# Gate computation of a linear recurrence in three pieces between weight-panel splits, and a one-panel shift in layer 1

**Profiler page.** How to read it: one execution, slowest core, us unless ns; L and a number is a source line. 1 busy time by engine, 2 the same in 40 slices (tenths; PEclk the granted TensorE clock), 3 DMA queues, 4 the chain that set the end, 5 groups by cost and what they waited for, 6 DMA issues and landing times.

```text
span 2562.0 us, 34882 instructions
## 1 busy us (share of the span) xinstructions
PE 2412.2 (94%) x13745; PEld 2039.6 (80%) x13745; DVE 1799.2 (70%) x1711; ACT 1374.0 (54%) x1357; POOL 31.5 (1%) x25
## 2 busy tenths in 40 slices
PE   6898999998998699999999999999979998999998
PEld 6898899988898588888888888888847864568967
DVE  5764655556754688888888888888875645557684
ACT  5463555546472476767676767676742220333362
POOL 0100000000100000000000000000010000000000
PEclk9999999998999899999999999999999998799999
DMA  6233566653333398989898989898931210025400
GB/s 244 83 139 142 184 245 246 246 196 116 115 135 146 119 375 329 375 329 376 329 375 330 374 330 375 329 375 330 373 125 52 97 66 0 1 68 105 108 1 17
DMA packets 81646, 531.70 MB, mean 208 GB/s; under 512 B 16919, under 2 KB 17080, under 8 KB 17336
## 3 DMA queue, kind: packets, MB, share of 16 engines
q1 hardware_dynamic: 80560, 525.21, 55.5%
q10 hardware_dynamic: 968, 4.78, 0.5%
HBM read 528.90 MB, written 1.05 MB: 207 GB/s over the span
## 4 chain that ended last, share of the span: by engine, by line
PE 83%; DVE 10%; ACT 4%; issue 2%; DMA 0%; ACTq 0%; DVEq 0%; SPq 0%
PE ps L419 80%; PE ps L1146 1%; ACT arena L1215 1%; ACT B_high L1215 1%; PE ps L861 1%; DVE ring_low L1842 1%; DVE arena L1949 1%; DVE arena L1956 1%; DVE arena L1966 1%; ACT L1215 0%; ACT P_high L1215 0%; DVE arena L1941 0%; DVE hT L1806 0%; DMA cst<-consts 0%; DVE rstd L1800 0%
## 5 line engine op out<-in xcount | busy, mean ns | idle before, releaser
L2174 DVE TENSOR_TENSOR ring_low<-ring,M_high 128x2048 fp32r<-128x2048 f32 x336 | 760.8, 2289 | 123.9 <-ACT M_high L1215 112.2
L1215 ACT ACTIVATE M_high<-ring 128x2048 fp32r<-128x2048 f32 x336 | 631.8, 1909 | 3.4 <-DMA ring<-panels 2.9
L419 PE MATMUL ps<-M_high,xe_parts 128*128 128x512 f32 x1792 | 599.4, 397 | 2.4 <-DVE xe_parts L2185 2.4
L419 PEld LDWEIGHTS ps<-M_high,xe_parts 128*128 128x128 f32 x1792 | 336.5, 188 | 70.2 <-DVE xe_parts L2185 2.6
L419 PE MATMUL ps<-ring_low,xe_parts 128*128 128x512 f32 x896 | 349.8, 390 | 0.0
L2046 DVE TENSOR_TENSOR W_low<-ring,W_high 128x2048 fp32r<-128x2048 f32 x66 | 149.9, 2290 | 101.8 <-ACT W_high L1215 101.7
L419 PE MATMUL ps<-h_parts,B_high 128*128 128x256 f32 x1024 | 194.0, 291 | 20.3 <-DVE ring_low L1842 12.4
L1215 ACT ACTIVATE arena<-ps 128x256 f32<-128x256 f32 (+3 forms) x243 | 115.9, 477 | 177.5 <-PE ps L419 148.0
L419 PE MATMUL ps<-h_parts,ring_low 128*128 128x256 f32 x704 | 204.1, 290 | 0.0
L419 PEld LDWEIGHTS ps<-ring_low,xe_parts 128*128 128x128 f32 x896 | 168.6, 188 | 32.3
L419 PEld LDWEIGHTS ps<-h_parts,B_high 128*128 128x128 f32 x1024 | 165.4, 199 | 22.4 <-DVE ring_low L1842 13.1
(11 more groups left out here) (270 smaller groups left out, 4478.8 us busy)
## 6 DMA issues: line engine op xcount, KB each, us to landing
ring<-panels SPq DMA_DIRECT2D x496, 1024.0 KB, 4.8
arena<-rpb SPq DMA_DIRECT2D x32, 64.0 KB, 8.2
cst<-consts SPq DMA_DIRECT2D x1, 1760.5 KB, 8.5
xT<-x SPq DMA_DIRECT2D x1, 1024.0 KB, 4.8
cT<-ctx ACTq DMA_DIRECT2D x1, 1024.0 KB, 7.7
arena<-dft ACTq DMA_DIRECT2D x1, 1024.0 KB, 9.4
y<-xT ACTq DMA_DIRECT2D x1, 1024.0 KB, 3.9
proj<-w ACTq DMA_DIRECT2D x1, 512.0 KB, 6.2
```

Source lines behind the costliest of these rows:

```text
L419: return nc.tensor.matmul(o, w, m, start=start, stop=stop, skip_group_check=skip)
L1215: return nc.scalar.activation(o, i, fn, **kw)
L2174: V.tensor_tensor(wide_low(q, 0, PW), ring[:, (q % RING) * PW:(q % RING + 1) * PW], moe_high(q, 0, PW).bitcast(F32), ALU.subtract).then_in ...
```

**Old kernel.**

| what | value |
|---|---|
| median of 3 runs | 2561.75 us |
| profiled execution: time, span | 2563.84 us, 2562.0 us |
| mean granted TensorE clock | 0.969 |
| busy: PE, DVE, ACT | 2412.2, 1799.2, 1374.0 us |
| layer 1: ScalarE's copies of panels 1 and 2 start | 587.75 and 593.51 us |
| layer 1, 590 to 612 us: PE busy, granted clock | 20.75 us, 1.00 |
| layer 1, 612 to 632 us: PE busy, granted clock | 9.93 us, 0.66 |
| layer 1, 632 to 656 us: PE busy, granted clock | 20.42 us, 0.95 |
| layer 1, 720 to 760 us: PE busy, granted clock | 40.00 us, 1.00 |

**Reference program.**

```python
def hybrid_mixer(h, w_in, lb, out_norm, w_branch_a, w_branch_b, w_out):
    proj = jnp.einsum('bsd,dn->bsn', h, w_in)
    hq, hf, hi, hog, sq, sk, sv, ga, gb = jnp.split(proj, _split_points(), axis=-1)
    ...
    zf = hh(hf)
    log_f = jnp.logaddexp(jnp.log(lb), jnp.log1p(-lb) + jax.nn.log_sigmoid(zf))
    k_in = (1.0 - lb) * jax.nn.sigmoid(-zf)
    o_a = hgrn2_chunkwise(jax.nn.silu(hh(hq)), k_in, hh(hi), log_f)
    o_a = rms_norm(o_a, out_norm) * jax.nn.silu(hh(hog))
    ...
    o_b = stick_breaking_attention(sh(sq), sh(sk), sh(sv))
    ...
    y = (jax.nn.sigmoid(ga) * jnp.einsum('bsn,nd->bsd', o_a, w_branch_a)
         + jax.nn.sigmoid(gb) * jnp.einsum('bsn,nd->bsd', o_b, w_branch_b))
    return jnp.einsum('bsd,de->bse', y, w_out)
```

**Modification.** The prelude becomes three pieces. The magnitude of the gate's input is made at i = 1, ahead of the split of panel 4, and its logarithm behind ScalarE's part of that split; the rest of the gates stays at i = 2; in layer 1 the second logarithm moves to i = 3 on ScalarE and the decay sums to i = 4 on VectorE, with a separate buffer `e1` for it. In layer 1 all steps of the recurrence and the stick attention follow one panel later (SHIFT 2 becomes 3). The branch products wait for the recurrence's part of y first, and for the stick part only at the second branch.

```diff
-        SHIFT = (1, 2)
+        SHIFT = (1, 3)
...
             def mix_out(layer):
-                pe.wait_ge(sem("y_parts_ready"), nth(pe, "y_parts_ready", 3))
+                pe.wait_ge(sem("y_parts_ready"), 3 * layer + 1)
...
                         q = take_split()
+                        if j == 0 and br == 1:
+                            pe.wait_ge(sem("y_parts_ready"), nth(pe, "y_parts_ready", 3))
...
                     t = i - SHIFT[layer]
-                    if i == 2:
-                        prelude()
+                    if i == 1:
+                        forget_log()
+                    elif i == 2 and layer == 0:
+                        hgrn_key()
+                    elif i == 3 and layer == 1:
+                        bounded_log()
...
-                def prelude():
+                def forget_log():
                     act.wait_ge(sem("forget_abs_ready"), nth(act, "forget_abs_ready"))
                     step(f(e0, e0, ACT.Exp))
...
                     f(e0, e0, ACT.Ln, bias=ones1).then_inc(sem("forget_log_ready"), 1)
+
+                def hgrn_key():
                     act.wait_ge(sem("key_exponent_ready"), nth(act, "key_exponent_ready"))
                     f(kk, e0, ACT.Exp).then_inc(sem("hgrn_key_ready"), 1)
-                    if layer == 1:
-                        act.wait_ge(sem("forget_abs_ready"), nth(act, "forget_abs_ready"))
-                        step(f(e0, e0, ACT.Exp))
-                        f(e0, e0, ACT.Ln, bias=ones1).then_inc(sem("forget_log_ready"), 1)
+
+                def bounded_log():
+                    act.wait_ge(sem("forget_abs_ready"), nth(act, "forget_abs_ready"))
+                    f(e1, e1, ACT.Exp).then_inc(sem("bounded_exp_ready"), 1)
+                    hgrn_key()
+                    act.wait_ge(sem("bounded_exp_ready"), 1)
+                    f(e1, e1, ACT.Ln, bias=ones1).then_inc(sem("forget_log_ready"), 1)
...
                 for i in range(IN1):
+                    if i == 1:
+                        dve.wait_ge(sem("proj_copied"), IN1 * layer + 2)
+                        forget_abs()
                     if i < IN1 - 3:
                         proj_part(p0, i + 3)
...
                     if i == 2:
-                        dve.wait_ge(sem("proj_copied"), IN1 * layer + 2)
-                        prelude()
+                        forget()
+                    if i == 2 + 2 * layer:
+                        decay_sums()
                     if t == 3:
-                        if layer == 0:
-                            dve.wait_ge(sem("hgrn_key_ready"), nth(dve, "hgrn_key_ready"))
+                        dve.wait_ge(sem("hgrn_key_ready"), nth(dve, "hgrn_key_ready"))
...
+                def forget():
                     step(V.memset(sc, 0.0))
                     dve.wait_ge(sem("forget_log_ready"), nth(dve, "forget_log_ready"))
                     step(V.scalar_tensor_tensor(lf, z, 0.0, e0, ALU.min, ALU.subtract))
                     if layer == 0:
                         signal(V.tensor_tensor(e0, lf, z, ALU.subtract), "key_exponent_ready")
-                    else:
...
+                        return
+
+                    step(V.scalar_tensor_tensor(lbs[:, 8:12], lbs[:, 0:4], 0.0, lbs[:, 4:8], ALU.min, ALU.subtract))
+                    step(V.tensor_tensor(lbs[:, 12:16], lbs[:, 8:12], lbs[:, 0:4], ALU.subtract))
+                    step(V.tensor_tensor(e0, lf, z, ALU.subtract))
+                    less = lbs[:, 0:4].unsqueeze(2).to_broadcast([P, 4, S])
+                    step(V.tensor_tensor(heads(lf), heads(lf), less, ALU.subtract))
+                    signal(V.scalar_tensor_tensor(e1, lf, -1.0, lf, ALU.mult, ALU.min), "forget_abs_ready")
+                    rest = lbs[:, 12:16].unsqueeze(2).to_broadcast([P, 4, S])
+                    signal(V.tensor_tensor(heads(e0), heads(e0), rest, ALU.add), "key_exponent_ready")
+
+                def decay_sums():
+                    if layer == 1:
                         dve.wait_ge(sem("forget_log_ready"), nth(dve, "forget_log_ready"))
-                        step(V.scalar_tensor_tensor(lf, lf, 0.0, e0, ALU.max, ALU.add))
+                        step(V.scalar_tensor_tensor(lf, lf, 0.0, e1, ALU.max, ALU.add))
                         log_lb = lbs[:, 8:12].unsqueeze(2).to_broadcast([P, 4, S])
                         step(V.tensor_tensor(heads(lf), heads(lf), log_lb, ALU.add))
                     for h in range(4):
```

More of the change, by code:

```diff
@@ L1265, in project1 @@
             def project1(layer):
-                prelude, level, hgrn_square, hgrn_root = hgrn(layer)
+                forget_log, hgrn_key, bounded_log, level, hgrn_square, hgrn_root = hgrn(layer)
                 y_high, stick_log, stick_exp = stick()
@@ L1341, in hgrn @@
                 E = [e0, arena[:, 4096:5120]]
-                def prelude():
+                e1 = arena[:, 5120:6144]
+                def forget_log():
                     act.wait_ge(sem("forget_abs_ready"), nth(act, "forget_abs_ready"))
@@ L1369, in hgrn_root @@
                     f(E[1], bank(2, 2), ACT.Sqrt, bias=eps1).then_inc(sem("hgrn_root_ready"), 1)
-                return prelude, level, hgrn_square, hgrn_root
+                return forget_log, hgrn_key, bounded_log, level, hgrn_square, hgrn_root
             def stick():
@@ L1845, in project1 @@
             def project1(layer):
-                prelude, level, merged, hgrn_normed = hgrn(layer)
+                forget_abs, forget, decay_sums, level, merged, hgrn_normed = hgrn(layer)
                 stick_softplus, stick_weights, y_low = stick()
@@ L1899, in hgrn, with forget_abs @@
                 heads = lambda a: a.rearrange("p (h t) -> p h t", h=4)
-                def prelude():
+                def forget_abs():
                     if layer == 1:
@@ L1980, in hgrn_normed @@
                     announce("hgrn_done")
-                return prelude, level, merged, hgrn_normed
+                return forget_abs, forget, decay_sums, level, merged, hgrn_normed
             def stick():
```

**Effect.** The kernel needs nearly the same time, 0.3% less.

The changed kernel takes 2552.38 us (median of 20 runs, 2542.95 to 2558.77), the kernel before 2559.00 us (20 runs, 2554.44 to 2575.01): a ratio of 0.997, 95% interval 0.9956 to 0.9984. It is faster, by 6.6 us in the medians. The prediction had 2559.0 us from a base of 2561.75 us, 2.75 us less, and held "within 0.3%" for likeliest; the measured change is at 0.3%, more than twice as large. That 2559.0 is also the median that 20 runs gave for the unchanged kernel is chance; what has to be compared is the change, 2.75 us forecast and 6.6 us measured.

The account below looks back on a forecast made before the run. TensorE in layer 1's projection was taken as bound by VectorE's panel splits. 2561.75 - 2.0 (layer 0) - 5.8 (one panel) + 1.5 (clock) + 3.5 (stick weights) gave about 2559 us, 8 in 10 between 2552 and 2563.

Parts of the forecast that it names:

- within 0.3%: Whole kernel: measured time within 0.3% of the kernel before, chance 0.73; faster by more had 0.20, slower 0.07.
- the 11.3 us wait: Layer 1's projection: TensorE's 11.3 us idle for panel splits behind VectorE's scans goes, but the gain is only 5.8 us.
- Layer 0, said to give 2.0 us: Layer 0: forget magnitude and logarithm move ahead of panel 2's end, so level 0 comes about 2 us sooner.
- The idle time at that place: Layer 1, ahead of level 0: TensorE ends panel 7 at 622.4 us and waits about 8.3 us for the scaled queries.
- One panel more: Layer 1: TensorE gets one panel done before it waits at level 0, a gain of 5.8 us.
- The clock's price behind that wait: Layer 1, around the new wait at level 0: the granted clock falls there too, costing about 1.5 us.
- The stick weights' price: End of layer 1: last stick weights come behind two splits, 11.7 us after panel 20, TensorE ready after 8.0; costs 3.5 us.

Follow-up runs that it names:

- layer 0's part alone: Against the kernel before, only layer 0's gates are made in pieces, layer 1 and the branch products' wait unchanged: 2551.24 us, ratio 0.9973.

**Why the prediction was wrong in its size, and where it was right.**

**The main cause of the gain.** The gates no longer stand in one piece in front of the panels' splits, so that the steps of both projections reach layer 1's branch gates sooner. Counted from the start of layer 0's projection (ScalarE's first cast of its input), those gates come after 752.0 and 751.7 us in two traces of the changed kernel, and after 756.6 and 756.7 us in two of the kernel before. Of these 4.6 to 5.0 us, 2.6 to 2.8 are layer 0's and 2.1 to 2.3 layer 1's. The medians fell by 6.6 us, somewhat more than that. The runs of the variants go with it: within their uncertainty, the sooner the gates, the shorter the mean time.

| kernel | to layer 1's branch gates, us | mean time, us | runs |
|---|---|---|---|
| before | 756.6, 756.7 | 2558.7 | 79 |
| layer 0's part, with two clears of a buffer (1.8 us) put on VectorE in layer 0 | 756.3 | 2556.8 | 12 |
| layer 0's part alone | 753.7 | 2553.1 | 12 |
| changed, without the shift by one panel | 752.3 | 2553.3 | 12 |
| changed | 752.0, 751.7 | 2552.1 | 32 |
| changed, last stick weights ahead of two splits | 749.6 | 2548.4 | 12 |

A mean of 12 runs is uncertain by 1 to 2 us.

**What TensorE's own account says.** In layer 1 it isn't the 11.3 us wait that was won. From the start of the layer to its gates TensorE stood idle for 23.15 us before (209.81 less 186.66 busy) and for 22.41 us in the changed kernel (207.74 less 185.33), 0.7 us less. Its matmuls are as many, and the 1.3 us by which they took less time go with the mean granted clock, 0.94 and 0.96. The two stretches, first the kernel before's (start and end, length, then PE, PEld, DVE, ACT, POOL busy, granted clock, DMA share, GB/s):

```profile
566.67:776.48 209.81, 186.66 (x1476) 181.33 (x1476) 142.31 (x110) 120.62 (x113) 10.69 (x8) 0.94 0.35 123
...
564.70:772.44 207.74, 185.33 (x1476) 180.35 (x1475) 142.33 (x110) 120.55 (x113) 10.66 (x8) 0.96 0.36 125
```

A second pair of traces has 0.6 us less idle and 1.6 us less busy time.

**What isn't located.** In the stretch behind layer 1's gates, up to the first expert, both traces of the changed kernel lose 4.5 us again in code that the change doesn't touch. It is the clock: the matmuls are as many and TensorE is idle for as long (29.7 and 29.6 us), but busy for 67.1 us and not 62.4, at a mean granted clock of 0.75 and not 0.83; again first the kernel before:

```profile
776.48:868.60 92.12, 62.44 (x385) 56.42 (x383) 40.77 (x57) 20.51 (x19) 0.00 (x0) 0.83 0.22 81
...
772.44:869.07 96.63, 67.08 (x385) 59.69 (x383) 40.78 (x57) 20.52 (x19) 0.00 (x0) 0.75 0.21 77
```

From the last expert on, traces of one program differ by more than the whole gain. The stretches, in us:

| stretch | before | before, 2nd trace | changed | changed, 2nd trace |
|---|---|---|---|---|
| layer 0's first cast to its branch gates | 198.68 | 198.70 | 196.09 | 195.89 |
| to the start of layer 1 | 348.11 | 348.08 | 348.17 | 348.16 |
| to layer 1's branch gates | 209.81 | 209.92 | 207.74 | 207.65 |
| to the first expert | 92.12 | 92.16 | 96.63 | 96.62 |
| to the last expert | 1005.10 | 1007.01 | 1005.58 | 1008.01 |
| to the second block's first output sum | 389.39 | 373.24 | 375.20 | 382.15 |

So at the last expert these traces show no gain any more (1873.70 and 1876.74 us before, 1874.65 and 1876.72 changed), and where the 6.6 us of the medians come from behind the gates they don't show. Over all runs the time goes with TensorE's granted clock, which is 0.9733 on average over 32 runs of the changed kernel and 0.9706 over 79 of the one before. At an equal granted clock the gain is smaller: at 0.972 the runs average 2553.9 against 2555.4 us (13 and 9 runs), at 0.974 2550.5 against 2553.1 (3 and 8). That doesn't split the gain into work and clock, since the mean clock also counts the places that the change touched (0.66 before and 0.80 changed, from 612 to 632 us).

**Layer 0, said to give 2.0 us: right in its cause, 0.6 to 0.8 us too small.** Magnitude and logarithm of the gates went ahead of the third panel's end; TensorE's wait of 2.90 us for query and key went down to 0.58, and layer 0 got 2.6 to 2.8 us shorter. With this part alone it got 2.8 us shorter.

**The 11.3 us wait won't come back as 11.3 us: right.** It is gone, and TensorE waited 6.4 us in front of level 0 instead. I had walked level 0 to 630.7 us, layer 0's gain not counted; it was ready at 628.46, which with the 1.97 us that the layer started earlier is 630.4. The idle time at that place was walked as 8.3 us; TensorE did 1.95 us of matmuls of its own in it and waited 6.42, in sum 8.4. One panel more (5.76 us) was done by then.

**The clock's price behind that wait, said to be 1.5 us: near.** Level 0 was ready 2.50 us sooner than before and the first softplus of the stick attention came 0.38 us sooner (one panel later by the shift), so that 2.1 us were lost between them; 0.5 of it level 0 had won against the start of the layer (-1.97), which leaves 1.6 us. Level 0's 16 matmuls alone took 3.78 us, not 2.05, at a granted clock of 0.50 behind the 6.42 us of idle. The Trainium skill, page "TensorE: Matmul & The Clock Gate", Part 1, says that the gate opens and closes by how busy the engine has lately been, between 1.2 and 2.4 GHz; the trace agrees at this place. It doesn't in the second block's first attention: there the clock is 0.50 from 2170 to 2200 us of one trace of the kernel before, while TensorE is shown busy for 10.00 of each 10 us.

**The stick weights' price, said to be 3.5 us: too large.** This term of the sum was mis-sized. It was 2.1 us (the -4.04 us at layer 1's gates, less the -1.97 at the layer's start, the +1.59 of the clock and the -5.76 of the panel). The weights came 11.8 us after panel 20's copy started, as walked (11.7), but TensorE was ready after 9.2 us, not 8.0, so that it waited 2.53 us. With the weights made ahead of the two splits that wait was gone and layer 1 took 2.1 to 2.2 us less: the cause was right, the size missed. This term (1.4 us) and layer 0's (0.6 us) make the forecast 2.8 us where the traces of the two projections show 4.6 to 5.0.

**What stood in no term: the clock elsewhere.** The prediction priced the clock only behind the one wait and took all code behind layer 1 as unmoved. It does move: from layer 1's gates to the last expert, the same code, the full traces need 1097.0 to 1104.6 us (776.42 to 1873.46 with layer 0's gain spent again, 772.09 to 1876.72 in the changed kernel), and from there to the second block's first output sum 373.2 to 389.4 us. With the price of the stick weights, taking the rest as constant without a reason is the step that failed. That all beyond 4 us was scatter of the second block, my first account, doesn't hold either. With the second block left out, the changed kernel was 10.7 us faster than the one before (1874.99 and 1885.67 us, 5 runs each; the means differ by 8.1 us), and three of its five runs had a mean granted clock of 0.984, which no run of the other two kernels without that block reached (0.979 at most). One of the three was traced: its clock shows no dip in layer 0's levels (1.00 from 60 to 100 us) and it started its gates at 767.65 us, 8.95 us ahead of the kernel before without that block (776.60), but also 4.4 us ahead of the full changed kernel, whose code up to there is the same. Its lead is in part luck of that run.

**What stays open.** That the higher clock comes with the change is seen in the averages (0.9733, 0.9706); how a shorter wait at one place makes dips at others rarer isn't shown, and in the stretch ahead of the first expert both traces of the changed kernel have the lower clock. Spending layer 0's 1.8 us again on VectorE brought the median from 2551.2 back to 2557.6 us, which speaks for a link with where the steps lie in time, but the two ratios (0.9973 and 0.9998) have overlapping intervals. The Trainium skill, same page and part, says that the activity monitor isn't restarted by a kernel, so that the point of a clock change varies from run to run. The two traces of the kernel before, whose spans differ by 11.5 us (2562.0 and 2550.5) with one program, fit that but don't show it to be the cause.

**What to carry to other kernels.**

When a long chain on a helper engine starves TensorE, cutting it into pieces between the splits moves the wait to the first step that needs the chain's end. The gain is the work that TensorE gets done meanwhile, here one panel of 5.76 us less the prices paid later, not the wait of 11.3 us: layer 1 got 2.1 to 2.3 us shorter, and TensorE's idle time in it only 0.7. Shifting a pipeline by one step lays its last step behind whatever stands in the later slot: reorder that slot (it was worth 2.1 to 2.2 us here). Count from marks inside the program, and not from the start of the span, which alone moved these traces by up to 1.1 us. Two traces can't be compared beyond the changed part before a second trace of the same kernel has shown how far that part moves by itself.

**What the runs showed of the hardware that I had not expected.**

- In the first attention of the second block the granted clock falls to half near its start (0.50 to 0.68 from 2160 to 2170 us in every full trace) while TensorE is shown 94 to 96% busy; in the 10 us ahead of it it was busy for 7.2 to 7.4 us. It is back at 1.00 at times from 2170 us on, at times only behind 2200 us: 30 matmuls per 10 us become 49. That is most of the 16 us by which one program differs there (389.4 and 373.2 us from the last expert to the second block's first output sum).
- The stretch ahead of the first expert has the same matmuls in all traces (384 or 385) and takes 91.8 to 96.6 us, with TensorE busy for 62.0 to 67.1 us at a mean granted clock of 0.83 to 0.75. Both traces of a full kernel agree within 0.04 us, but the kernel before needs 94.3 us there, at 0.78, when the second block is left out.
- A change of ScalarE's table cost 1.28 us and no more: the next activation started 0.02 us behind it (48.22 + 1.28 to 49.52 us in layer 0 before). The Trainium skill, page "ScalarE: Activation LUTs", section "What ACT_TABLE_LOAD costs", has the same load, but a drain of about 1.38 us with each; no such gap is in this trace, and the measurement decides.
